# 4096 unused bytes behind each partition's row of the streamed weights

### Which function is being tuned?

```python
def hybrid_mixer(h, cos, sin, w_in, ...):          # D_MODEL 1024, SEQ 512
    proj = h @ w_in
    ...
    y_a = sliding_window_attention(qa, ka, heads(va, SWA_KV_HEADS), swa_sinks)
    ...
    y_b = moba_attention(qb, kb, heads(vb, MOBA_HEADS))
    ...
    y_c = rms_norm(o_c, gla_out_norm).reshape(B, S, GLA_WIDTH) * jax.nn.silu(r_gate)
    g = jax.nn.sigmoid(gates.reshape(B, S, N_BRANCH, D))
    merged = (g[:, :, 0] * (y_a @ w_branch_swa)
              + g[:, :, 1] * (y_b @ w_branch_moba)
              + g[:, :, 2] * (y_c @ w_branch_gla))
    return merged @ w_out

def swiglu(h, w_gate, w_up, w_down):
    return (jax.nn.silu(h @ w_gate) * (h @ w_up)) @ w_down

def reference(x, positions, ...):
    for l in range(DEPTH):                         # DEPTH 1
        h = rms_norm(x, attn_norm[l])
        x = x + hybrid_mixer(h, cos, sin, ...)
        h = rms_norm(x, ffn_norm[l])
        x = x + swiglu(h, w_ffn_gate[l], w_ffn_up[l], w_ffn_down[l])
    return x
```

### What was edited?

Behind each partition's row of every chunk, 1024 float32 (4096 bytes) of zeros are laid into the stream in memory. They are never read: each DMA has the same number of rows of the same length as before, and only the distance from row to row in memory, and from chunk to chunk, is larger. Rows of 8192 bytes begin 12288 bytes apart.

```diff
+ROW_ROOM = 1024
+
...
             CHUNKS.append((_off, _cols))
             CHUNK_STEP.append(0)
-            _off += P * _cols
+            _off += P * (_cols + ROW_ROOM)
...
-                src = bass.AP(weights.tensor, first, [[cols, P], [1, cols]])
+                src = bass.AP(weights.tensor, first, [[cols + ROW_ROOM, P], [1, cols]])
                 sp_.dma_start(ring[s][:, 0:cols], src).then_inc(w_landed[s], 16)
...
         for k, n in pieces(kt, per):
-            parts.append(panel[name][k * P:(k + n) * P].reshape(n, P, w).transpose(1, 0, 2).reshape(-1))
+            rows = np.zeros((P, n * w + ROW_ROOM), np.float32)
+            rows[:, :n * w] = panel[name][k * P:(k + n) * P].reshape(n, P, w).transpose(1, 0, 2).reshape(P, -1)
+            parts.append(rows.reshape(-1))
```

### What did one profiled run look like?

The page is one execution under the profiler, slowest core; times in us unless marked ns, Lnnn a source line. Parts: engine busy times, 40 slices in busy tenths (PEclk is TensorE's granted clock), DMA queues, the critical chain, the costliest instruction groups (busy, mean ns, idle before and its releaser), DMA issues.

```text
span 236.9 us, 4089 instructions; the slowest of 8 cores (235.1 to 236.9 us)
## 1 busy us (share of the span) xinstructions
PE 225.7 (95%) x1417; PEld 143.0 (60%) x1417; DVE 101.9 (43%) x273; ACT 70.2 (30%) x137; POOL 11.0 (5%) x36
## 2 busy tenths in 40 slices
PE   7699999999999999999899999999999999999755
PEld 7699888733757888525345888665533333456443
DVE  3388894767689986046733231041303121211000
ACT  4476720547594232566211221401101010000000
POOL 6730000000000000000000000000000000000000
PEclk9889999999999999999999999999999999999999
DMA  5999999999999999999999999999999999999981
GB/s 142 299 298 351 329 360 332 352 339 345 346 328 313 328 331 340 342 339 342 344 332 337 339 343 337 343 340 333 332 313 350 331 350 351 326 330 351 331 285 36
DMA packets 12692, 76.34 MB, mean 322 GB/s; under 512 B 1408, under 2 KB 1792, under 8 KB 5504
## 3 DMA queue, kind: packets, MB, share of 16 engines
q1 hardware_dynamic: 12672, 76.08, 95.7%
HBM read 75.81 MB, written 0.26 MB: 321 GB/s over the span
## 4 chain that ended last, share of the span: by engine, by line
PE 74%; DMA 18%; SPq 3%; DVE 2%; ACT 1%; issue 1%; DVEq 0%; ACTq 0%
PE PS L950 36%; PE PS L996 25%; DMA ring<-in_weights 15%; PE PS L1007 4%; DMA x_all<-in_x_T 3%; SPq L399 2%; PE PS L1136 1%; ACT pw L572 1%; PE PS L1244 1%; PE PS L1069 1%; PE PS L1213 1%; PE PS L1084 1%; PE PS L997 1%; PE PS L1254 1%; DVE mx L830 1%
## 5 line engine op out<-in xcount | busy, mean ns | idle before, releaser
L997 PE MATMUL PS<-ring,hO 128*64 128x512 f32 (+1 forms) x176 | 73.1, 567 | 0.0
L996 PE MATMUL PS<-ring,hO 128*64 128x512 f32 (+1 forms) x176 | 73.1, 567 | 0.0
L996 PEld LDWEIGHTS PS<-ring,hO 128*64 128x64 f32 x176 | 23.1, 137 | 40.7 <-issue 40.5
L950 PE MATMUL PS<-whi,hT_h 128*128 128x512 f32 (+2 forms) x144 | 40.2, 376 | 2.0 <-ACT whi L481 2.0
L950 PE MATMUL PS<-whi,hT_l 128*128 128x512 f32 (+2 forms) x144 | 38.0, 359 | 0.0
L950 PE MATMUL PS<-ring_lo,hT_h 128*128 128x512 f32 (+2 forms) x144 | 38.0, 359 | 0.0
L950 PEld LDWEIGHTS PS<-whi,hT_h 128*128 128x128 f32 x144 | 25.7, 198 | 6.8 <-issue 3.8
L481 ACT ACTIVATE whi<-ring 128x512 fp32r<-128x512 f32 (+2 forms) x40 | 20.7, 542 | 28.9 <-PE PS L950 26.0
L950 PEld LDWEIGHTS PS<-whi,hT_l 128*128 128x128 f32 x144 | 26.0, 194 | 3.8
L950 PEld LDWEIGHTS PS<-ring_lo,hT_h 128*128 128x128 f32 x144 | 25.8, 192 | 3.8
L662 DVE TENSOR_TENSOR ring_lo<-ring,whi 128x512 fp32r<-128x512 f32 (+2 forms) x40 | 22.6, 590 | 11.7 <-ACT whi L481 11.0
(11 more groups left out here) (271 smaller groups left out, 242.8 us busy)
## 6 DMA issues: line engine op xcount, KB each, us to landing
ring<-in_weights SPq DMA_DIRECT2D x56, 1024.0 KB, 20.1
ring<-in_weights SPq DMA_DIRECT2D x12, 768.0 KB, 23.5
ring<-in_weights SPq DMA_DIRECT2D x7, 512.0 KB, 14.2
ring<-in_weights SPq DMA_DIRECT2D x4, 272.0 KB, 7.7
x_all<-in_x_T SPq DMA_DIRECT2D x2, 512.0 KB, 7.4
x_all<-in_x_T SPq DMA_DIRECT2D x1, 768.0 KB, 10.8
ring<-in_weights SPq DMA_DIRECT2D x2, 256.0 KB, 24.8
x_all<-in_x_head SPq DMA_DIRECT2D x1, 264.0 KB, 3.0
```

Source lines behind the costliest of these rows:

```text
L950: return mm(PS[:, KV_BANK[name][j], c0:c0 + w], (hT_l if part == 1 else hT_h)[:, k, rows], weights_, start=k == 0 and part == 0 and not (s ...
L996: mm(PS[0:OWN, BANK[name], 0:a], lhs, slot_of(name, k, 0, a), start=k == 0, stop=k == kt - 1)
L997: mm(PS[OWN:P, BANK[name], 0:a], lhs, slot_of(name, k, a, w), start=k == 0, stop=k == kt - 1).then_inc(pe_steps, 1)
```

### How long did it take before?

| what | before |
|---|---|
| time, median of 3 runs | 240.15 us (239.64 to 240.86) |
| span of the profiled execution, slowest core | 236.9 us |
| TensorE matmul busy | 225.7 us (95%) |
| VectorE, ScalarE, GpSimd busy | 101.9, 70.2, 11.0 us |
| moved by DMA | 76.34 MB, mean 322 GB/s |
| spans of the 8 cores | 235.1 to 236.9 us |

### What was predicted before the run?

The prediction took the weight stream to bound the kernel; its only term, the read rate, was put at zero on 240.15 us, and it forecast 240.4 us, with a range of 236.5 to 245.5.

### Faster or slower?

Slower: a run takes 0.71% more time than it did.

The kernel after the change takes 241.88 us in the median of 12 runs, the kernel before 240.11 us in 12 runs beside it. The ratio is 1.0071, with a 95% interval of 1.0049 to 1.0093. So 1.7 us were lost.

The account below looks back on a forecast made before the run.

Parts of the forecast that it names:

- likeliest case: Whole kernel: time stays within 0.5% of before, forecast at 240.4 us; chance 0.43.
- The stream of weights bounds the kernel, and a slower stream is paid for in full: Whole kernel: DMA share 1.00 from 20 to 220 us; 76.34 MB at about 340 GB/s are 225 us of 236.9.
- some 5: Behind the last long wait for the ring transfer: only some 5 us of matmuls and the last sum.
- No byte, packet or instruction is added: Weight transfers: still 56 of 1024 KB and 12 of 768 KB, rows as long as before, unused room never read.
- The distance from row to row leaves no mark, so the sum is zero: Weight reads: 342 GB/s with 6144-byte rows beside 337 to 343 with 8192-byte rows, so 240.15 us plus nothing.
- The way to the slower side, gaps that break up one contiguous read of 1 MB and cost 2%: Weight reads: 333 GB/s for 340, so 225 us become 229.5 and the time 244.7 us; slower by over 0.5% had 0.30.
- The missing term, put at zero: Weight stream: the change's only term, the read rate, expected to add nothing, give or take 1% or 2.3 us.

### Why was the prediction right in its range and wrong in its likeliest case?

The main cause of the measured outcome (1.0071, 1.7 us) is this: of the 81 transfers of weights, seven have rows of 4096 bytes, and the room of 4096 bytes puts those rows 8192 bytes apart. At that distance some of the seven are read slower, while the DMA engines are busy all the time, and the stream is what the kernel waits for. In the change the packets of the four early ones (panel `kb`) took 225 ns for 193, those of the one at the end of `down0` 293 for 188, and those of the two in `down1` 209 for 197. The run that shows it best is the full change with those seven rows at 12288 bytes: its time was 0.9995 of that of the kernel before (0.9968 to 1.0021). With the room behind all rows but those of the seven, nothing measurable was lost either (0.9965, 0.9885 to 1.0045). The mean time of a packet of 4096 bytes in each layout:

| where the room is | rows 8192 apart | 10 to 40 us | 205 to 220 us | from 221.5 us |
|---|---|---|---|---|
| nowhere (before) | none | 193 ns | 188 ns | 197 ns |
| behind all rows (the change) | all seven | 225 ns | 293 ns | 209 ns |
| behind the seven's rows alone | all seven | 239 ns | 294 ns | 211 ns |
| behind all but the seven's rows | none | 198 ns | 190 ns | 191 ns |
| behind each chunk, in one piece | none | 202 ns | 202 ns | 196 ns |
| 8192 bytes behind rows of 8192 | none | 192 ns | 182 ns | 194 ns |
| behind all rows, the seven at 12288 | none | 201 ns | 197 ns | 193 ns |
| behind the early four's rows alone | early four | 223 ns | 186 ns | 196 ns |
| behind the late three's rows alone | late three | 196 ns | 300 ns | 191 ns |
| nearly all rows in pieces of 4096 bytes, 8192 apart | pieces | 212 ns | 204 ns | 194 ns |
| the same pieces, 12288 apart | none | 196 ns | 197 ns | 199 ns |

(Means over the cores at full clock, of one execution each. But for the last two rows, the three columns of times hold the early four with a few packets of the input, the one transfer at the end of `down0`, and the two in `down1`. In the last two rows they hold the pieces of all transfers that pass then.)

**The stream of weights bounds the kernel, and a slower stream is paid for in full: right.** The last long wait for a transfer ended at 231.69 us instead of 229.33, 2.36 us later, and the profiled span grew from 236.9 to 239.4 us. Some 0.7 us of this is, as an estimate, scatter between the two executions. Behind that wait stand 7.6 and 7.7 us; the prediction named some 5, the matmuls and the last sum, but this is the same in both kernels. Before, the stretches from 20 to 220 us of the slowest core went at 333 to 343 GB/s. The Trainium skill, page "HBM Reference", section "Specifications (TRN2)", gives a core about 358 GB/s while both cores of a pair stream. The trace's rates lie below that; an estimate from the page's figure is that no layout could have raised them by more than 4 to 8%.

**No byte, packet or instruction is added: right.** Both kernels have 12692 packets and 76.34 MB, and TensorE was busy for 225.7 and 225.3 us.

**The distance from row to row leaves no mark, so the sum is zero: wrong, and this is the step that failed.** It was inferred from stretches in which rows of 6144 and of 8192 bytes pass, both laid end to end, so that no unused room was ever among what was compared. The prediction also spoke of one distance, 12288 bytes, where the change gives rows of 8192 bytes that distance, rows of 6144 bytes 10240 and rows of 4096 bytes 8192. The seven transfers of 512 KB stood in the page without being looked at. For the long rows the step held: with the room behind all others (0.9965, 0.9885 to 1.0045) or with rows of 8192 bytes 16384 bytes apart (0.9997, 0.9944 to 1.0049) no loss was measured. The missing term, put at zero, is 1.7 us.

**The way to the slower side, gaps that break up one contiguous read of 1 MB and cost 2%: right in sign, wrong in cause and too large.** The large transfers lost nothing measurable; the loss is 0.7% and comes from the small ones. The same room in one piece behind each chunk cost nothing either (cores 240.05 us, before 240.04), so it is not the longer stretch of memory or the start addresses.

**The time of 240.4 us, within 236.5 to 245.5:** the measured 241.88 us lies inside, 1.5 us above the likeliest case. "Slower by over 0.5%" had been given 0.30, less than "within 0.5%" with 0.43.

What stays open is the size and its split. The early four alone gave 1.0096 (1.0065 to 1.0128) and the late three alone 1.0024 (1.0000 to 1.0048); in the trace of the change itself the input and weights came 0.9 us later at 6 MB, 1.1 us at 69 MB and 2.6 us at 75 MB, so that the late ones weigh more there. The early four alone cost the cores 2.0 us on one chip, while all seven together cost 0.8 us on another and 1.7 us of time in the change itself.

Open is also what makes this distance slow. It is not slow everywhere: with the room behind the early four alone, the first of them took 363 ns per packet and the other three 167 to 200 ns, at the same distance. If half of the memory's parts were simply left out at it, a whole stream of 4096-byte pieces 8192 bytes apart would be far slower than the 250.3 us that were measured, beside 244.2 us with the same pieces 12288 apart. In that stream the rows at the end of `down0` lay as in the change, and their packets took about 203 ns for the change's 293. So the experiments show that the kernel's loss goes with this distance in these seven transfers, but not that every read at this distance is slow.

### What carries over to other kernels?

Before rows are given room in memory, work out the new distance for every row length in the stream, not for the main one alone. Here the room was harmless, as far as could be measured, for 74 transfers, and cost 0.7% by seven small ones, whose distance became 8192 bytes with 4096 of them read. Where the stream bounds the kernel from start to end, as here, the time that such small transfers lose is paid for at the kernel's end. A run with the room in one piece behind each chunk, and one with it behind a single row length, tell the layout's effect from that of the addresses.

### What did the runs show of the hardware that was not expected?

The kernel took the same time, within what could be measured, with rows of 8192 bytes that had 0, 4096 or 8192 unused bytes behind each: core times of 240.04, 240.06 and 239.87 us. One transfer with rows of 4096 bytes, that at the end of `down0`, was read at 188 ns per packet with the rows end to end, at 197 ns with them 12288 bytes apart, and at 293 to 300 ns with them 8192 bytes apart, in three executions. The two in `down1` took 191 to 211 ns at the same distance of 8192 bytes.

The Trainium skill, page "DMA: Bandwidth & Descriptors", section "Latency and other measured facts", tells of copies with rows a power of two apart, at 207 GB/s for 512 KiB and 103 GB/s for 4 MiB, which 4 KiB of padding on the 4 MiB brought back to 214 GB/s, and calls the mechanism an inference. No run here has such distances. At the far smaller ones of this kernel the 4 KiB did nothing for rows of 8192 bytes, and for rows of 4096 bytes it was the padding itself that made the distance of 8192 bytes at which the loss appeared.

A packet of 8192 bytes took 307 ns at the least, 309 ns in the median and 385 to 386 ns in the mean, before and after. So most long packets took nearly the least time, and the mean is raised by the slow ones; the slowest tenth took over 600 ns.
